# Two weight tiles loaded earlier, smaller first roundings, and a reordered last normalisation in an encoder step

### What does this kernel compute?

```python
h = rmsnorm(x, g_mix_pre)
qkvu = h @ w_in                                  # 1024 -> 2048: q, k, v, u
attn = band_attention(q, kb, vb, ..., rel_bias)  # own chunk of 64 and 8 chunks before it
pool = multiscale_pool(u, ..., w_pool, pool_scale)
x = x + rmsnorm(concat([attn, pool]) @ w_out, g_mix_post)
hf = rmsnorm(x, g_ff_pre) @ w_ff1                # 1024 -> 4096
x = x + rmsnorm(square(relu(hf)) @ w_ff2, g_ff_post)
gate = sigmoid(x @ w_ple_gate)
x = x + rmsnorm(gate * (p @ w_ple), g_ple_post)

def rmsnorm(x, g):
    return x * lax.rsqrt(mean(x * x, axis=-1) + EPS) * g
```

### What was edited?

Four edits. (1) The loads of the third and fourth u tile are issued ahead of the q tiles. (2) The part of x tile 0 behind the first two key tiles is rounded as 128 columns and the rest, and TensorE works on the third token tile as soon as the 128 are there. (3) The second half of the first weight tile is rounded on ScalarE in two pieces of 256 columns, and the products with its high part go by these pieces. (4) In the last normalisation the reciprocal comes before the root; epsilon is a term added to the sum on TensorE (`eps_part`, set by GpSimd); and the final scaling, addition and store go in smaller pieces in a new order.

```diff
--- before.py
+++ after.py
@@ -76,6 +76,8 @@
 FIRST_TILES = 2
 SPLIT_AT = (0, 1, 3)
 FIRST_X = C_KEYS + FIRST_TILES * P
+MID_X = FIRST_X + P
+QUARTER = D_ATTN // 2
 
 WARM_UP = 9
 
@@ -85,7 +87,7 @@
 PIECES = ((0, 1), (1, 2), (2, 4), (4, 6), (6, 8))
 
 HALVES = (slice(0, KT // 2), slice(KT // 2, KT))
-Y_TENSOR, Y_VECTOR = ((4, 6), (6, 8)), ((0, 4),)
+Y_TENSOR, Y_VECTOR = ((4, 6), (6, 8)), ((0, 2), (2, 4))
 
 SETS = ((0, 3), (3, 6), (6, 7), (7, 8))
 
@@ -213,6 +215,7 @@
     xa = at("xa", [KT, OWN], ("own", KT * OB))
     p_own = at("p_own", [2, OWN], ("norm", XCB))
     r_root = at("r_root", [OWN], ("norm", 0))
+    eps_part = at("eps_part", [OWN], ("norm", 4 * OWN + 16))
 
     o_c = 0
 
@@ -272,6 +275,9 @@
         back_mm, sample_put = sem("back_mm"), sem("sample_put")
         map_mm, pool_put = sem("map_mm"), sem("pool_put")
         post_sq, post_y, post_sum = sem("post_sq"), sem("post_y"), sem("post_sum")
+        wv_quarter_high = sem("wv_quarter_high")
+        x_mid, x_mid_low = sem("x_mid"), sem("x_mid_low")
+        eps_made = sem("eps_made")
         rooted, root_product, x2_scaled, gate_scaled = sem("rooted"), sem("root_product"), sem("x2_scaled"), sem("gate_scaled")
         norm_mm, norm_root, norm_inv = sem("norm_mm"), sem("norm_root"), sem("norm_inv")
         gains_made, x_gained, scaled, g_put, n_sq, n_sum = sem("gains_made"), sem("x_gained"), sem("scaled"), sem("g_put"), sem("n_sq"), sem("n_sum")
@@ -381,7 +387,7 @@
             load_bias(0)
             load_bias(1)
             sp.dma_start(xa[:, :, :], x_t[:, :, C_OWN:C_OWN + OWN]).then_inc(xa_in, 16)
-            for r in range(W_Q, W_U):
+            for r in (W_U + 2, W_U + 3, *range(W_Q, W_U)):
                 load(r)
 
             sp.wait_ge(x_low, KT)
@@ -398,7 +404,7 @@
 
             sp.wait_ge(in_mm, 1)
             sp.dma_start(p_own[:, :, :], p_t).then_inc(p_in, 16)
-            for r in range(W_U, W_K1):
+            for r in (W_U, W_U + 1):
                 load(r)
             sp.wait_ge(v_put, 1)
             sp.dma_start(v_new, v_all[:, 0, :]).then_inc(v_out, 16)
@@ -426,11 +432,12 @@
             def store_y(lo, hi):
                 sp.dma_start(y_t[:, lo:hi, :], xb[:, lo:hi, :]).then_inc(y_out, 16)
 
+            sp.wait_ge(y_put, 1)
+            store_y(*Y_VECTOR[0])
             sp.wait_ge(y_copied, 1)
             store_y(*Y_TENSOR[0])
-            for n, piece in enumerate(Y_VECTOR):
-                sp.wait_ge(y_put, n + 1)
-                store_y(*piece)
+            sp.wait_ge(y_put, 2)
+            store_y(*Y_VECTOR[1])
 
             sp.wait_ge(y_out, 16 * (len(Y_TENSOR) + len(Y_VECTOR)))
             sp.wait_ge(k_out, 32 * PAIRS)
@@ -489,7 +496,8 @@
                 first, last = k == 0, k == KT - 1
                 w_hi, w_lo = w_part[s + 1][:, half], w_part[s][:, half]
 
-                pe.wait_ge(wv_high if k else wv_first_high, max(k, 1))
+                if k != 1:
+                    pe.wait_ge(wv_high if k else wv_first_high, k or 1)
                 t0 = 0
                 if k == 0:
                     t0 = FIRST_TILES
@@ -502,8 +510,18 @@
                     pe.wait_ge(wv_low, 1)
                     for t in range(t0):
                         pe.matmul(ps[:, t, :], xs[:, k, 0, token_tile(t)], w_lo, start=False, stop=False)
+                    pe.wait_ge(x_mid, 1)
+                    pe.matmul(ps[:, t0, :], xs[:, k, 0, token_tile(t0)], w_hi, start=True, stop=False)
+                    pe.matmul(ps[:, t0, :], xs[:, k, 0, token_tile(t0)], w_lo, start=False, stop=False)
+                    pe.wait_ge(x_mid_low, 1)
+                    pe.matmul(ps[:, t0, :], xs[:, k, 1, token_tile(t0)], w_hi, start=False, stop=False)
+                    t0 += 1
                 pe.wait_ge(x_high, k + 1)
-                for t in range(t0, KEY_TILES):
+                for cols, ready in ((slice(0, QUARTER), wv_quarter_high), (slice(QUARTER, D_ATTN), wv_high)) if k == 1 else ():
+                    pe.wait_ge(ready, 1)
+                    for t in range(KEY_TILES):
+                        pe.matmul(ps[:, t, cols], xs[:, k, 0, token_tile(t)], w_hi[:, cols], start=False, stop=False)
+                for t in range(t0, KEY_TILES) if k != 1 else ():
                     pe.matmul(ps[:, t, :], xs[:, k, 0, token_tile(t)], w_hi, start=first, stop=False)
 
                 pe.wait_ge(x_low, k + 1)
@@ -726,8 +744,11 @@
 
                 if n:
                     pe.wait_ge(norm_root, n)
+                if i == 2:
+                    pe.wait_ge(eps_made, 1)
+                    sums([eps_part[:, :]], True, False)
                 pe.wait_ge(post_sq, 4 * i + 3)
-                sums([sq[:, 6, :]], True, False)
+                sums([sq[:, 6, :]], i < 2, False)
                 pe.wait_ge(post_sum, 3 * i + 3)
                 sums([sq_sums[:, 3, :]], False, False)
                 if i < 2:
@@ -800,7 +821,7 @@
             for n, (lo, hi) in enumerate(Y_TENSOR):
                 pe.matmul(ps[:, Y_BANK[n], 0:(hi - lo) * OWN], ident[:, :], xa[:, lo:hi, :], start=True, stop=False)
             for n, (lo, hi) in enumerate(Y_TENSOR):
-                pe.wait_ge(y_scaled, n + 1)
+                pe.wait_ge(y_scaled, 2 * n + 1)
                 pe.matmul(ps[:, Y_BANK[n], 0:(hi - lo) * OWN], ident[:, :], yg[:, lo:hi, :], start=False, stop=True).then_inc(y_mm, 1)
 
         @block.scalar
@@ -838,9 +859,14 @@
                     act.wait_ge(first_x_in, 16)
                     times(xs[:, k, 0, 0:lo], x_raw[:, k, 0:lo], vec[:, G_PRE, k:k + 1]).then_inc(x_first, 1)
                 act.wait_ge(x_in[k], 16)
+                if k == 0:
+                    times(xs[:, k, 0, lo:MID_X], x_raw[:, k, lo:MID_X], vec[:, G_PRE, k:k + 1]).then_inc(x_mid, 1)
+                    lo = MID_X
                 times(xs[:, k, 0, lo:XC], x_raw[:, k, lo:XC], vec[:, G_PRE, k:k + 1]).then_inc(x_high, 1)
                 if k == 1:
-                    split_values()
+                    act.wait_ge(raw_in[slot_of(r)], 16)
+                    for q, done in ((D_ATTN, wv_quarter_high), (D_ATTN + QUARTER, wv_high)):
+                        copy(w_part[slot_of(r) + 1][:, q:q + QUARTER], v_raw[0][:, q:q + QUARTER]).then_inc(done, 1)
                 if k in SPLIT_AT:
                     i = SPLIT_AT.index(k)
                     lo, hi = KEY_PARTS[i]
@@ -970,7 +996,8 @@
                     act.activation(tiles_of(sq, g), tiles_of(gated, g), ACT.Square).then_inc(post_sq, 1)
 
             load_table(ACT.Sqrt)
-            norm(3, rs)
+            act.wait_ge(norm_inv, 4)
+            act.activation(rs[:, :], rs[:, :], ACT.Sqrt, scale=float(D_MODEL)).then_inc(norm_root, 1)
             for n, (lo, hi) in enumerate(Y_TENSOR):
                 act.wait_ge(y_mm, n + 1)
                 copy(xb[:, lo:hi, :], in_bank(Y_BANK[n], hi - lo)).then_inc(y_copied, 1)
@@ -1011,6 +1038,10 @@
                     split_values()
                 dve.wait_ge(x_in[k], 16)
                 dve.tensor_scalar(xg_s[:, k, :], x_raw[:, k, C_SAMPLE:XC], vec[:, G_PRE, k:k + 1], 1.0, ALU.mult, ALU.mult).then_inc(sample_gained, 1)
+                if k == 0:
+                    dve.wait_ge(x_mid, 1)
+                    gained_low(xs[:, 0, 1, lo:MID_X], x_raw[:, 0, lo:MID_X], vec[:, G_PRE, 0:1], xs[:, 0, 0, lo:MID_X]).then_inc(x_mid_low, 1)
+                    lo = MID_X
                 dve.wait_ge(x_high, k + 1)
                 gained_low(xs[:, k, 1, lo:XC], x_raw[:, k, lo:XC], vec[:, G_PRE, k:k + 1], xs[:, k, 0, lo:XC]).then_inc(x_low, 1)
                 if k:
@@ -1215,12 +1246,23 @@
                 if g == 1:
                     square_sums(2)
             dve.wait_ge(post_y, 12)
-            inverse(3, rs, rs)
-            for lo, hi in Y_TENSOR + ((0, Y_TENSOR[0][0]),):
+            dve.wait_ge(norm_mm, 4)
+            dve.reciprocal(rs[:, :], ps[:, SUM_BANK, 0:OWN]).then_inc(norm_inv, 1)
+            dve.wait_ge(norm_root, 4)
+
+            def scale(lo, hi):
                 mul(yg[:, lo:hi, :], yg[:, lo:hi, :], over_tiles(rs[:, :], hi - lo)).then_inc(y_scaled, 1)
-            dve.wait_ge(y_scaled, 3)
-            for lo, hi in Y_VECTOR:
+
+            def put(lo, hi, scaled_after):
+                dve.wait_ge(y_scaled, scaled_after)
                 add(xb[:, lo:hi, :], xa[:, lo:hi, :], yg[:, lo:hi, :]).then_inc(y_put, 1)
+
+            scale(*Y_TENSOR[0])
+            scale(*Y_VECTOR[0])
+            scale(*Y_TENSOR[1])
+            put(*Y_VECTOR[0], 2)
+            scale(*Y_VECTOR[1])
+            put(*Y_VECTOR[1], 4)
 
         @block.gpsimd
         def _(pool):
@@ -1287,6 +1329,7 @@
                 mul(yg[:, h, :], yg[:, h, :], over_tiles(rs[:, :], KT // 2)).then_inc(x1_scaled, 1)
                 pool.wait_ge(x1_scaled, n + 1)
                 add(xb[:, h, :], xa[:, h, :], yg[:, h, :]).then_inc(x1_put, 1)
+            pool.memset(eps_part[:, :], EPS * D_MODEL / P).then_inc(eps_made, 1)
 
 
 # ---- launch: eight cores; the host only lays the arrays out ----
```

### What does the profiler show before the change?

The page is one execution under the profiler, slowest core; times in us unless marked ns, Lnnn a source line. Parts: engine busy times, 40 slices in busy tenths (PEclk is TensorE's granted clock), DMA queues, the critical chain, the costliest instruction groups (busy, mean ns, idle before and its releaser), DMA issues.

```text
span 262.5 us, 4846 instructions; the slowest of 8 cores (260.5 to 262.5 us)
## 1 busy us (share of the span) xinstructions
PE 254.8 (97%) x2092; PEld 241.8 (92%) x2092; DVE 83.9 (32%) x186; ACT 67.8 (26%) x134; POOL 24.0 (9%) x40
## 2 busy tenths in 40 slices
PE   8999999997999999999999999999999999999992
PEld 7788888996989889899999999999999999999981
DVE  2689509105553425029024011110000000206454
ACT  3779217104323345232103011110000000004141
POOL 2135000000910000200700000000000000000000
PEclk9999999999999999999999999999999999999999
DMA  6999589997435718999999999999999998000002
GB/s 146 271 298 306 160 230 293 312 309 245 110 108 178 230 45 232 311 303 359 331 334 353 292 315 338 338 339 326 346 320 303 326 343 289 2 0 2 0 0 82
DMA packets 21956, 61.87 MB, mean 236 GB/s; under 512 B 4080, under 2 KB 6512, under 8 KB 21680
## 3 DMA queue, kind: packets, MB, share of 16 engines
q1 hardware_dynamic: 21648, 61.41, 74.0%
q10 hardware_dynamic: 288, 0.16, 0.2%
HBM read 60.30 MB, written 1.26 MB: 235 GB/s over the span
## 4 chain that ended last, share of the span: by engine, by line
PE 87%; DMA 6%; SPq 2%; DVE 2%; ACT 1%; issue 0%; DVEq 0%
PE ps L657 33%; PE ps L784 22%; PE ps L442 4%; DMA w_raw<-w_stream 4%; PE ps L444 4%; PE ps L443 4%; PE ps L507 4%; PE ps L511 3%; PE ps L514 3%; PE ps L569 2%; DMA x_raw<-x_t 2%; PE ps L597 2%; PE ps L584 2%; PE ps L717 1%; PE ps L722 1%; PE ps L472 1%
## 5 line engine op out<-in xcount | busy, mean ns | idle before, releaser
L657 PE MATMUL ps<-xg,w_raw 128*128 128x132 f32 x560 | 63.5, 276 | 0.0
L657 PEld LDWEIGHTS ps<-xg,w_raw 128*128 128x128 f32 x560 | 63.2, 190 | 0.0
L784 PE MATMUL ps<-hid,w_raw 128*128 128x132 f32 x512 | 57.8, 276 | 0.0
L784 PEld LDWEIGHTS ps<-hid,w_raw 128*128 128x128 f32 x512 | 57.7, 190 | 0.0
L931 ACT ACTIVATE sq<-ps 128x396 f32<-128x396 f32 (+1 forms) x8 | 3.1, 391 | 60.3 <-PE ps L784 55.4
L1195 DVE SCALAR_TENSOR_TENSOR hr<-ps,rf 128x264 f32<-128x264 f32 x16 | 6.7, 432 | 35.2 <-PE ps L657 34.7
L442 PE MATMUL ps<-xs,w_part 128*128 128x336 f32 x48 | 16.0, 334 | 1.4 <-DVE w_part L983 1.4
L543 PE MATMUL ps<-xg_own,w_raw 128*128 128x132 f32 (+1 forms) x128 | 16.3, 289 | 0.0
L952 ACT ACTIVATE hid<-hr 128x264 f32<-128x264 f32 x16 | 6.6, 423 | 37.1 <-DVE hr L1195 37.1
L543 PEld LDWEIGHTS ps<-xg_own,w_raw 128*128 128x128 f32 x128 | 16.2, 190 | 0.0
L657 PE MATMUL ps<-mix,w_raw 128*128 128x132 f32 x128 | 15.5, 278 | 0.0
(11 more groups left out here) (146 smaller groups left out, 300.3 us busy)
## 6 DMA issues: line engine op xcount, KB each, us to landing
w_raw<-w_stream SPq DMA_DIRECT2D x93, 512.0 KB, 16.2
bias<-bias_p SPq DMA_DIRECT2D x8, 320.0 KB, 4.0
x_raw<-x_t SPq DMA_DIRECT2D x7, 346.0 KB, 11.8
v_raw<-w_stream SPq DMA_DIRECT2D x3, 512.0 KB, 11.8
kc<-cache_k SPq DMA_DIRECT2D x1, 1024.0 KB, 10.0
vc<-cache_v SPq DMA_DIRECT2D x1, 1024.0 KB, 12.7
xa<-x_t SPq DMA_DIRECT2D x1, 528.0 KB, 16.7
v_raw<-w_stream SPq DMA_DIRECT2D x2, 256.0 KB, 5.0
```

Source lines behind the costliest of these rows:

```text
L657: mm = pe.matmul(out, w[:, k, :], right(k), start=(first and k == ks[0]), stop=(last and k == ks[-1]), skip_group_check=shared)
L784: mm = pe.matmul(out_at(1, m), w[:, k, :], hid[:, f, :], start=(f == 0), stop=(f == FT - 1))
```

### What were the times without the change?

| | |
|---|---|
| time, median of 3 runs | 265.91 us (265.74 to 286.77) |
| the profiled execution's own time | 264.52 us |
| its span, slowest core (core 3) | 262.5 us |
| spans of the 8 cores | 260.5 to 262.5 us |
| TensorE matmul busy | 254.8 us, 97% |
| VectorE, ScalarE, GpSimd busy | 83.9, 67.8, 24.0 us |
| TensorE in the chain that ended last | 87% |
| DMA traffic | 61.87 MB, mean 236 GB/s |

### Faster or slower?

Change in run time: -0.6%.

The changed kernel took 264.82 us in the median of 23 runs (263.42 to 286.63), the kernel before 265.91 us in the median of 23 (264.54 to 308.29). The ratio of the times is 0.994 with a 95% interval of 0.9918 to 0.9963: about 1.6 us, or 0.6%, faster.

A forecast was written before the change was run, and what follows sets the result against it. TensorE, busy 97% of the span, was taken to set the end almost everywhere; shortening three waits by 0.3 + 1.4 + 0.3 = 2.0 us gave 263.9 us, range 262.9 to 265.3.

The forecast's parts named there:

- The middle gain: After the u tiles: TensorE's 1.38 us wait for the low part of the second key weights goes whole, 1.4 us.
- the gain at the start: Smaller pieces of x tile 0 and the first weights shorten TensorE's waits, counted together as 0.3 us.
- Two gains of 0.25 us: At the start: 128-column piece of x tile 0 and quarter of the first weights each release TensorE some 0.25 us sooner.
- The second gain: First weights, second half: a quarter takes about 0.4 us instead of 0.63 us, releasing TensorE some 0.25 us sooner.
- The end: Last normalisation and stores: scaling starts sooner, more operations cost 0.1 us, a smaller last store returns 0.1 us; 0.3 us.
- the first term: Last normalisation: reciprocal runs beside the table load, root follows, scaling starts near 257.2 instead of 257.48 us.
- The way to the other side: Early 1 MB displaces the q tiles; TensorE waits 3.4 us there and gains only the other 0.6 us: 268.7 us.

### Why the prediction held, and which of its terms did not

**The forecast.** 263.9 us, within 2%, from three gains of 0.3, 1.4 and 0.3 us. Measured were 264.82 us and a ratio of 0.994, about 1.6 of the 2.0 us. The middle gain was the right one, with its mechanism; the way in which the gain at the start was to arrive was wrong.

**The main cause.** Most of the gain is the wait of TensorE for the weights of the second key tile, taken away by loading two of the four u tiles (1 MB) ahead of the q tiles. That alone made the kernel 0.9958 (0.9927 to 0.999) of the time before, about 1.1 of the 1.6 us. The whole change with these two loads back in their old place measured 1.0008 (0.9969 to 1.0046). That second figure makes the loads look larger than they are: in five of its eleven runs one core took 264.7 us or more, and the one of them that was profiled had waited 3.3 us for its first x tile, which the loads do not touch. Counted by the slowest core of each die, about 0.5 us of gain stayed without the early loads (262.85 against 263.4 us in the median), and 0.3 us of that is what the new end brings. On the chip where the early loads alone were run, the slowest core of a die took 262.4 us in the kernel before, 261.5 us with the loads alone and 261.7 us (nine dies only) with all but the loads. So the loads are the largest single part, and their share is known to some tenths of a microsecond only.

The mechanism is the queue: in both kernels the key weights are issued near 49 us, but ScalarE could begin to round them in the median of the cores at 58.5 us before and at 55.6 us after, since two tiles fewer lay ahead of them. It takes 2.37 us from there to the first key product (1.06 us of rounding, 1.24 us for the low part, and the steps between). Against the end of the last u product the weights were between 0.98 us early and 1.38 us late before, and 3.3 to 3.8 us early after. The Trainium skill, in "DMA: Bandwidth & Descriptors", section "Queues, rings and completion order", states that each DMA engine takes the descriptors of a queue in ring order; the trace agrees, since ScalarE's start on the landed weights moved by 2.9 us while their issue stayed.

**Its size.** The forecast let the weights land up to 3.4 us sooner; it was 2.9 us, and more than the wait needed. It took the 1.4 us from the slowest core of one profile and warned that other cores may have less. So it is: on four of the 8 cores of before that wait was at most nil, on two more 0.06 us, and then 0.34 and 1.38 us. The median core did not gain in the two profiles (261.0 us in both). A run ends with its slowest core, though. In that profile the slowest core (262.5 us) is the one with the 1.38 us, while the next (262.3 us) lost 0.34 us to this wait and 1.0 us at the start. In the four profiles of other kernels without the early loads the longest such wait was 0.2 to 0.9 us. So 1.4 us was the upper end of what the wait costs, and the early loads alone brought about 1.1 us (0.3 to 1.9).

**The start, where the step failed.** Two gains of 0.25 us were counted as 0.3 us, carried along by a TensorE that "then runs without a wait". The first did come: from ScalarE's start on the rest of x tile 0 to TensorE's first product with it, 0.69 us became 0.45 us (core 3 of both). But it went into the next wait, for the second half of the first weights, which seven of the 8 cores had (0.2 to 0.9 us). ScalarE rounds these weights when they have landed and x tile 1, which it takes first, has landed and is rounded; the pieces of x tile 0 change nothing about either. On the core shown here x tile 1 came last, on four others the weights. The timeline of the changed kernel on core 3 (start, duration, in brackets the idle time and its releaser):

```profile
6.67 0.83 ACT L833 ACTIVATE xs<-x_raw,vec 128x128 fp32r<-128x128 f32 x2 [1.62 <-DMA x_raw<-x_t]
...
7.12 0.50 PE L514 MATMUL ps<-w_part,xs 128*128 128x512 f32 x1
...
9.93 0.87 ACT L833 ACTIVATE xs<-x_raw,vec 128x692 fp32r<-128x692 f32 x1 [1.23 <-DMA x_raw<-x_t]
...
10.71 0.71 ACT L830 ACTIVATE w_part<-v_raw 128x256 fp32r<-128x256 f32 x2
...
11.25 1.41 PE L523 MATMUL ps<-w_part,xs 128*128 128x256 f32 x10 [0.85 <-ACT w_part L830]
```

TensorE starts at 7.12, finishes the first k tile early, and idles 0.85 us at L523. The second gain, from the quarters, was 0.13 us instead of 0.25: 0.54 us from ScalarE's start to TensorE's (11.25 - 10.71) instead of 0.69 us (10.61 - 9.92 on the same core before). The Trainium skill, in "ScalarE: Activation LUTs", section "What ACT_TABLE_LOAD costs", gives an activation with immediate operands 186 ns and 0.833 ns a column, so halving the columns does not halve the time. The trace agrees for the whole piece (0.63 us for 512 columns; an estimate from that page is 0.61) and for the two quarters (0.71 us together; the estimate is twice 0.40 less the 0.09 by which the page lets neighbours overlap). Where TensorE does not wait, the quarters cost: from the start of the ten products of 256 columns to that of the next group it took 1.24 us (core 7 of after), and 1.15 us with five of 512 columns (core 7 of before). What arrives later can be read off too. From ScalarE's start on these weights to the first q product it took 34.8 to 34.9 us on the nine cores that waited in the kernel before and in the changed kernel without the start pieces, and 34.7 us on the seven that waited in the changed kernel. So the 0.13 us of the quarters arrive whole, and nothing of the gain at x tile 0. The start term is 0.1 us by these rows, and not 0.3. The times are too coarse to show it: with the start pieces taken out of the change the kernel measured 0.9959 (0.9924 to 0.9993), which overlaps with the 0.994 of the whole.

**The end.** The forecast had 0.3 us: 0.28 from the reciprocal beside the table load, 0.1 lost to more operations, 0.1 back from a smaller last store. The stretch from the last sigmoid to the end fell from 8.2 us to 8.1 us in the median of the cores, and to 7.9 us with this part alone and in two more profiles that have it. The terms came out as 0.22 us, 0.14 us lost, and a last store that lands 2.2 instead of 2.5 us after its issue (2.2 to 2.5 us by core in the changed kernel). The sum held; the smaller store was undervalued. The reason given for the first term was not right, though: in the changed kernel the table load runs from 253.80 to 255.08 us and the reciprocal starts at 255.09 us, so it does not run beside the load. Reciprocal and root still follow one another. What is saved is the root's wait behind the load and the small activation that goes with it (0.20 us), which are over before the root is due.

**The way to the other side.** It was that the early 1 MB delays the q tiles, and TensorE waits 3.4 us. No core waited for a q tile, in any profile. The q tiles were displaced: the last of them landed at 38.9 to 41.1 us in the changed kernel, by core, and at 37.0 to 39.6 us in the kernel before. But the first q product starts at 44.7 us at the earliest, on each core 3.9 us or more behind that landing, so there was room for the 1 MB ahead of them.

### What carries over to other kernels?

A wait for a transfer is not always cured at that transfer: look at what stands ahead of it in its queue, and send the part whose slot is free anyway in an idle stretch before. Count a gain early in a pipeline only up to the next wait that hangs on a landing; behind it nothing of the gain is left. Where the time is that of the slowest of several cores, look at a wait on all of them: a wait that was nil on four of 8 cores and 1.4 us on one stood behind about 1.1 of the 1.6 us gained here.

### What did the runs show beyond that?

The waits for landings vary by core and run far more than anything this change did to the arithmetic. One core waited 3.3 us for its first x tile in one profile (the change without the early loads). Its granted clock fell to 1.2 GHz in that wait and stayed there until about 14 us, so its first q product came 4.3 us behind the median core, and it ended at 265.1 us, where the other seven took 260.1 to 262.1 us. Nothing of it is won back later, since the 189.8 us from the first scores to the last sigmoid are alike on all cores to 0.2 us.

A new wait of 0.2 to 0.8 us for the first u tile, just behind the q products, appeared in some profiles:

```profile
52.82 9.14 PE L561 MATMUL ps<-xg_own,w_raw 128*128 128x164 f32 x64 [0.32 <-DMA w_raw<-w_stream]
```

With the early loads it was on one core of the whole change (0.32 us; on three more the products took 0.2 to 0.3 us longer without a wait being listed) and on four of the kernel without start pieces (0.17 to 0.46 us), but on none with the early loads alone. Without early loads it was there too, on one core each of the change without early loads (0.84 us) and of the start alone (0.41 us), and on none of the kernel before, where one core took 0.2 us longer. So the early loads are not needed for it; what causes it stays open, and it takes a part of the gain where it comes.
